# Reading the experts of a step once on SyncE, between the gate and the down loads

## What was changed

SyncE reads experts and flags of a step once. It reads those of step n + 2 in step n, behind the gate loads of step n + 1 and ahead of the wait for the down products; it keeps them in registers for the gate and up loads (step n + 1 of SyncE's program) and for the down loads (step n + 2). The reading ahead of the wait for the gate products is dropped, and so is the second reading of the same words ahead of the down loads. The experts of step 1 are read once before the first step.

```diff
--- before.py
+++ after.py
@@ -1393,27 +1393,31 @@
             sp.wait_ge(s.y_read, 2 * n + 2)
             sp.dma_start(y_slots[n * P:(n + 1) * P], ysb[n % YBUFS]).then_inc(y_out[n % YBUFS], 16)
 
+        present, coming = [None], [experts_of(1)]
+
         def step(pair, i, last):
             n = pair * 2 + i
+            after = None
             if not (last and i == 1):
-                coming = experts_of(n + 1)
                 sp.wait_ge(s.gate_done, pair * 2 + (i + 1))
-                for q, expert, new in coming:
+                for q, expert, new in coming[0]:
                     load_gate(q, expert, new)
                 if i == 0 and pair < 2 * H:
                     load_v(pair)
+                if n + 2 < STEPS:
+                    after = experts_of(n + 2)
             if not is_first(pair, i):
-                present = experts_of(n)
                 sp.wait_ge(s.down_done, n)
-                for q, expert, new in present:
+                for q, expert, new in present[0]:
                     load_down(q, expert, new)
                 store_y(n - 1)
                 if i == 1 and 1 <= pair <= 2 * H:
                     store_states(pair - 1)
             if not (last and i == 1):
                 sp.wait_ge(s.up_done, pair * 2 + (i + 1))
-                for q, expert, new in coming:
+                for q, expert, new in coming[0]:
                     load_up(q, expert, new)
+            present[0], coming[0] = coming[0], after
 
         def between(pair):
 
```

## The computation

```python
def _hmoe(x, w_rg, b_rg, w_re, b_re, w1, w3, w2):
    xt = x.reshape(B * T, D)                      # 1032 tokens, D = 1024
    ...                                           # top group, then top 2 of its 4 experts
    gate = jnp.einsum('nk,nke->ne', wts, jax.nn.one_hot(eid, N_EXPERTS, dtype=F32))
    a = jnp.einsum('nd,edf->nef', xt, w1)         # w_gate, 1024 x 256 for each expert
    u = jnp.einsum('nd,edf->nef', xt, w3)         # w_up,   1024 x 256
    hdn = jax.nn.silu(a) * u * gate[..., None].astype(x.dtype)
    return jnp.einsum('nef,efd->nd', hdn, w2).reshape(B, T, D)   # w_down, 256 x 1024
```

## Where the time went without the edit

| | us |
|---|---|
| median of three runs | 1084.29 |
| the three runs | 1082.26, 1084.29, 1090.52 |
| span of the profiled execution | 1091.5 |
| TensorE busy in it | 1013.1 (93%) |
| VectorE / GpSimd / ScalarE busy in it | 607.7 / 282.5 / 255.7 |

### Its profile

One profiled execution on the slowest core, in us unless ns is written; L12 is line 12 of the kernel. 1 busy time (PEld: TensorE's weight loads), 2 busy tenths in 40 slices (PEclk: granted clock), 3 DMA queues, 4 the chain that ended last, 5 costly groups with the idle time before them and its releaser, 6 DMA issues.

```text
span 1091.5 us, 17677 instructions
## 1 busy us (share of the span) xinstructions
PE 1013.1 (93%) x6952; PEld 627.9 (58%) x6952; DVE 607.7 (56%) x1040; ACT 255.7 (23%) x524; POOL 282.5 (26%) x234
## 2 busy tenths in 40 slices
PE   7989999999999988999999999997888899899746
PEld 4768878865555555656666666553544455455322
DVE  1898732256676677696685685555233243342137
ACT  1302011214323233333333333211111111111113
POOL 2943320001111143453353353201000000000056
PEclk9999999999999999999999999998999899999968
DMA  8111112240000245000100100297799776967666
GB/s 344 39 39 49 39 39 77 77 138 12 20 10 11 87 180 195 22 25 15 39 22 18 40 23 17 78 353 330 271 372 352 259 267 222 360 225 231 236 229 256
DMA packets 36101, 153.29 MB, mean 140 GB/s; under 512 B 5975, under 2 KB 10647, under 8 KB 26563
## 3 DMA queue, kind: packets, MB, share of 16 engines
q1 hardware_dynamic: 30354, 129.13, 32.4%
q0 software_dynamic: 5248, 18.94, 4.9%
q10 hardware_dynamic: 432, 4.35, 1.0%
HBM read 320.47 MB, written 23.84 MB: 315 GB/s over the span
## 4 chain that ended last, share of the span: by engine, by line
PE 76%; DVE 11%; DMA 8%; issue 2%; SPq 1%; POOL 1%; ACT 0%; DVEq 0%; POOLq 0%; ACTq 0%
PE psum L1883 11%; PE psum L861 9%; PE psum L878 9%; PE psum L1962 9%; PE psum L1480 5%; PE psum L1516 5%; PE psum L1505 5%; PE psum L906 4%; DMA x_cm<-in_w_up 3%; PE psum L1528 2%; DMA weight_slots<-in_w_gate 2%; PE psum L1912 2%; DMA hg_q<-in_w_down 1%; PE psum L1875 1%; PE psum L1465 1%
## 5 line engine op out<-in xcount | busy, mean ns | idle before, releaser
L1962 PE MATMUL psum<-weight_slots,x_cm 128*128 128x512 f32 x256 | 112.5, 592 | 0.0
L1883 PE MATMUL psum<-x_cm,weight_slots 128*128 128x258 f32 x448 | 101.8, 385 | 3.9 <-DVE conv_qk L2239 1.7
L1883 PEld LDWEIGHTS psum<-x_cm,weight_slots 128*128 128x128 f32 x448 | 85.8, 192 | 17.6 <-DVE conv_qk L2239 2.2
L1601 POOL DMA_INDIRECT scratch<-x_rows,hg_k x20 | 19.0, 951 | 279.2 <-ACT scratch L1556 118.9
L1505 PE MATMUL psum<-weight_slots,scratch 128*32 128x256 f32 x1280 | 78.9, 402 | 10.4 <-DMA weight_slots<-in_w_gate 7.5
L1480 PE MATMUL psum<-conv_qk,scratch 128*32 128x512 f32 x320 | 77.0, 625 | 10.2 <-issue 7.5
L1883 PE MATMUL psum<-scratch,weight_slots 128*128 128x258 f32 x336 | 77.4, 388 | 2.7 <-DVE hg_q L2228 2.0
L1516 PE MATMUL psum<-conv_qk,scratch 128*32 128x256 f32 x640 | 72.6, 379 | 6.8 <-DMA x_cm<-in_w_up 6.8
L1962 PEld LDWEIGHTS psum<-weight_slots,x_cm 128*128 128x128 f32 x256 | 47.4, 190 | 53.6 <-issue 53.6
L1480 PE MATMUL psum<-hg_q,scratch 128*32 128x512 f32 x320 | 77.0, 626 | 0.0
L906 PEld LDWEIGHTS psum<-scratch 128*128 128x128 f32 x448 | 57.9, 192 | 25.4 <-issue 23.7
(11 more groups left out here) (454 smaller groups left out, 1845.6 us busy)
## 6 DMA issues: line engine op xcount, KB each, us to landing
weight_slots<-in_w_gate SPq DMA_DIRECT2D x80, 1024.0 KB
conv_qk<-in_w_up SPq DMA_DIRECT2D x40, 1024.0 KB
conv_qk<-in_w_down SPq DMA_DIRECT2D x40, 1024.0 KB
hg_q<-in_w_down SPq DMA_DIRECT2D x40, 1024.0 KB
hg_decay<-in_w_up SPq DMA_DIRECT2D x20, 1024.0 KB
x_cm<-in_w_up SPq DMA_DIRECT2D x20, 1024.0 KB
weight_slots<-in_w_units SPq DMA_DIRECT2D x7, 1024.0 KB, 4.9
weight_slots<-in_w_tok SPq DMA_DIRECT2D x3, 2048.0 KB, 7.7
```

Of the source, the lines that this page charges most:

```text
L1883: i = mm(PS[:, bank + n, 0:TH_ // 2], weights[:, k], moving[:, k, n * (TH_ // 2):(n + 1) * (TH_ // 2)], start=(k == 0), stop=(k == KH - 1))
L1962: i = mm(PS[:, bank, :], xT[:, k, c * P:(c + 1) * P], w_slot(g)[:, k, :], start=(k == 0), stop=(k == KD - 1))
```

## Timing with the edit

About level: a run takes 0.48% less time than it did.

The changed kernel takes 1082.81 us (median of 20 runs, 1077.13 to 1108.36), the kernel before 1087.45 us (20 runs). The ratio is 0.9952, with a 95% interval of 0.9934 to 0.9969: 5.2 us faster, 3.4 to 7.2 by the interval. The ratio leaves out the run of 1108.36 us, which ran in a slower state (granted clock 0.931, where the others have 0.973 to 0.981), so it is not quite that of the two medians. The forecast was 1083.5 us by a gain of 0.8 us; the change is clear of noise and several times that size.

What follows compares the result with a forecast made beforehand. The prediction took TensorE to bound the kernel where the change acts, with SyncE only feeding it weights. From 1084.3 us it took off 0.8 us for one earlier gate transfer: 1083.5 us, range 1078 to 1090.

Steps and rivals of the forecast that it cites:

- TensorE bounds the steps, and the issue of a transfer counts where a step waits for one: Whole steps: gate, turns, down and up products run one after the other on TensorE; SyncE's issue moment counts at weight waits.
- SyncE is seldom late, so most of the 33 us of register loads saved are worth nothing: SyncE's register loads: about half go, 19 x 1.74 = 33 us, mostly hidden while SyncE stands waiting for TensorE.
- At the gate loads, the reading dropped is on the path in one step, for 0.8 us.: Gate loads: the removed reading counts in six steps at most, 10.5 us; the chain shows one, issued 0.8 us earlier.
- At the down loads the reading stays, with other words in it, so nothing is won.: Down loads: SyncE still waited for TensorE in 17 of 19 steps and a reading stays there, so no gain.
- A wait that gets shorter is worth its own length and no more.: Gate transfer that one step waits for: issued 0.8 us earlier, counted in the sum as 0.8 us.
- The way to slower, by gate transfers that start earlier and take a share of the DMA engines.: Six late steps: earlier gate transfers slow awaited up or down transfers, up to 1094.8 us; slower by over 1%: 0.05.
- The sum, 1084.3 - 0.8 = 1083.5 us.: Whole kernel: time before of 1084.3 us less the 0.8 us won at one step's gate loads gives 1083.5 us.

## Review

### Why the prediction found the range and missed the cause

The main cause of the measured gain, 5.2 us (ratio 0.9952, interval 0.9934 to 0.9969), is that a step's down transfers are issued earlier. The kept registers bring the address that the gate load had worked out, so four address products of 0.133 us each no longer stand between the wait for the down products and the transfers. With the registers kept for the down loads alone, and the reading ahead of the gate wait left where it was, the kernel took 0.9938 of the time before (0.9905 to 0.9971); with the gate side freed alone, that is with everything changed but the four products put back, it took 1.0011 (0.9977 to 1.0044). In the traces, the down products and the waits for their weights account for 4.0 of the 5.9 us by which TensorE's lost time in this stage fell.

- *TensorE bounds the steps, and the issue of a transfer counts where a step waits for one.* Held. TensorE stood idle ahead of its products for 25.4 us in the trace before and 22.6 after.
- *SyncE is seldom late, so most of the 33 us of register loads saved are worth nothing.* Held. It stood waiting at 13 of 19 gate waits and 17 of 19 down waits before, at all 19 of both after; the kernel with the registers kept for the down loads alone waits at only 11 of the gate waits and has the whole gain.
- *At the gate loads, the reading dropped is on the path in one step, for 0.8 us.* The mechanism is in the trace: in that step the first gate transfer left 1.10 us behind the gate products before and 0.29 after, TensorE's wait for it was 3.02 us before and 2.32 after, and the gate products behind it took 5.35 and 3.66. Over all steps little of that is left: the gate products with their waits lost 11.6 us before and 11.0 after. In the times it can't be told from nothing: with the gate side freed alone the ratio is 1.0011 with an interval of 0.7%, and 0.8 us is 0.07%.
- *At the down loads the reading stays, with other words in it, so nothing is won.* This is the step that failed. It counted the readings, which indeed were hidden ahead of the wait in 17 of 19 steps, and not what their registers are used for behind it. The first down transfer left 0.29 us behind the down products before and 0.06 after, the last one 1.62 and 0.58 (medians). The trace before had the sign of it: four down issues took 2.2 us from the first product to the last issue in one step, where four up issues, whose addresses were worked out already, took 0.5.
- *A wait that gets shorter is worth its own length and no more.* A second term was missing from the sum. The products behind a wait may run at 1.2 GHz: 6.38 us at a granted clock of 0.56 before, 3.64 us at 1.00 after, in the same step, and 3.1 of the 5.9 us by which the two traces differ is such time. The Trainium skill, on the page TensorE: Matmul & The Clock Gate, section "What's actually happening", says that the throttled state is the default and activity releases it. The trace before agrees: the granted clock was 0.86 over the 4.4 us of the wait and 0.56 in the products behind it. Which wait brings it down is not settled by its length alone: 2.85 us was followed by 6.49 us of products with the four address products put back, 2.86 us by 3.64 in the changed kernel.
- *The way to slower, by gate transfers that start earlier and take a share of the DMA engines.* It did not show: with the gate side freed alone the time is that of before, within the interval.
- *The sum, 1084.3 - 0.8 = 1083.5 us.* That it came within 0.7 us of the measured 1082.81 is luck. Its base, the median of three runs, lay 3.2 us below the 1087.45 of twenty, and its gain 4.4 us below the measured one; the two errors nearly cancel.

The sensitivity was measured as well. With the one reading that is left put behind the down wait, so that in 17 of 19 steps the first down transfer leaves 1.9 us or more behind the products and not 0.06, the kernel takes 19.7 us more than the changed one (ratio to before 1.0133), part of it perhaps by up transfers, which left 0.3 to 1.6 us later in eight steps; the same reading behind the gate wait costs 8.5 us (1.0030).

Two things stay open: how much of the gain hangs on the first of a step's four down transfers and how much on the last, and whether the share of the clock in it, half in single executions, holds in the mean of many.

### What to carry to other kernels

Between a wait and the transfer that it releases, count every instruction of the issuing engine, register work too: what can be worked out ahead of the wait, or taken from registers that an earlier load has used, should not stand behind it. Here four address products in each step were worth about the whole gain of 5.2 us. When a change keeps a value, ask what is derived from it and where that derivation stands, not only what the reading costs. And where a step waits for weights, price an issue delay above its own length: the products behind the wait may run at half the clock.

### What the runs showed of the hardware

An address product on SyncE holds its queue for 0.133 us (0.151 in the form with two times the expert), a transfer issue mostly 0.073 us, but up to 0.68. Down products that waited for their weights started 0.09 to 0.13 us behind the last landing of a down transfer. A register load of four words took 0.862 us at least, and up to 3.149 us before, 3.483 us in the kernel that kept its reading ahead of the gate wait. In the trace before, all 17 loads over 1 us fell where the DMA engines were busy for more than 0.8 of the time, but so did 44 of the 59 shorter ones; 15 of the 17 stand between the issue of the up transfers and the wait for the gate products. The Trainium skill, on the page DMA: Bandwidth & Descriptors, section "Latency and other measured facts", puts the floor of a register load at about 600 ns; here none, of four words each, was under 862.
